# The first mixer's opening in another order, with the second piece of the first weight block's low half subtracted on GpSimd

### What is the reference?

```python
m = silu(c) @ mod_w[l] + mod_b[l]            # six vectors of 1024: shift, scale, gate, ...
h  = rms_norm(x, norm1_g[l]) * (1.0 + sc1) + sh1
hc = rms_norm(ctx, norm1_g[l]) * (1.0 + csc1) + csh1
q, k, v, ua, va = split_proj(h @ w_in)       # w_in: 1024 x 1792
kc, vc = split(hc @ w_in[:, Q_W:Q_W + 2 * KV_W], 2)
attn = window_attention(q, k, v, kc, vc, sink)
mix  = chunk_gmlp(ua, va, w_s, b_s)
y = concatenate([attn, mix]) @ w_out
x = x + g1 * y
```

### What was edited?

In the opening SP now loads first only the 136 columns of the constants that the opening reads (identity and the picking columns); W1 to W8 come ahead of `ctx`, and the rest of the constants behind halves 0 to 2. W11 is issued in the opening. The context is neither squared, normalised, turned nor copied there, and PE no longer multiplies chunks 0 and 1 there. ACT casts W8 in two pieces of 1024 columns, each followed by four columns of `x_high`. DVE subtracts the first piece and GpSimd the second one. In the mixer the context is squared (ACT), normalised (DVE), turned (`turn_context`, PE) and shaped out of PSUM in 16 pieces of 128 x 128 (ACT), and the order on PE, SP, ACT and DVE is another. Of the names of semaphores some are shared with later stages; that changes no order.

```diff
@@ -410,45 +410,47 @@
-def opening(kit, dram, rows, bias, xc, hcT, x_hi, x_lo, junk, sc, gains, first_halves):
+def opening(kit, dram, rows, bias, xc, x_hi, x_lo, sc, gains, first_halves):
...
         def _(sp):
             cols_in.up(sp.dma_start(cols[:], dram["columns"]), 16)
             W.issue(sp, 1)
-            consts_in.up(sp.dma_start(kit.consts[:], dram["consts"]), 16)
+            ident_in.up(sp.dma_start(kit.consts[:, 0:P + 8], dram["consts"][:, 0:P + 8]), 16)
             x_in.up(sp.dma_start(x[:], dram["x"].rearrange("a (t p) d -> p (a t) d", p=P)), 16)
-            W.issue(sp, 3)
+            W.issue(sp, nb + 1)
             xc_in.up(sp.dma_start(xc, dram["ctx"].rearrange("a (t p) d -> p (a t) d", p=P)), 16)
-            W.issue(sp, nb + 1)
+            W.issue(sp, nb + 3)
             rows.begin(sp)
+            consts_in.up(sp.dma_start(kit.consts[:, P + 8:], dram["consts"][:, P + 8:]), 16)
             kit.count("gains_landed").up(sp.dma_start(kit.gains[:], dram["gain_columns"].rearrange("p (v k) -> p v k", k=KD)), 16)
             sp.wait_ge(cleared.sem, 2)
             for dst, _, src in bias:
                 rows.biased.up(sp.dma_start(dst, src), 16)
-            W.issue(sp, nb + 3)
+            W.issue(sp, nb + 4)
 
...
             def turn(j):
                 i, k = jobs[j]
+                pe.wait_ge(ident_in.sem, 16)
                 pe.wait_ge(normed.sem, n0 + i + 1)
-                if j >= 4:
-                    pe.wait_ge(out_x.sem, ox0 + j - 3)
                 for a in range(4):
-                    mm = nc.tensor.transpose(kit.bank[j % 4][:, a * P:(a + 1) * P], normal[i][:, (k + a) * P:(k + a + 1) * P],
-                                             kit.ident)
+                    mm = nc.tensor.transpose(kit.bank[j][:, a * P:(a + 1) * P], h[:, i, (k + a) * P:(k + a + 1) * P], kit.ident)
                 turned.up(mm)
 
             for b in (3, 4, 5):
                 first(b)
-            for j in range(4, 8):
-                turn(j)
             column(0)
             for b in (6, 7):
                 first(b)
             column(1)
-            rows.multiply(pe, 2)
...
+            act.wait_ge(x_in.sem, 16)
+            for i in range(NT):
+                kit.act(nc.scalar.activation(h[:, i], x[:, i], ACT.Square, accum_out=ss[:, 0, i:i + 1]))
+            W.wait(act, nb)
             act.wait_ge(out_x.sem, ox0 + 4)
-            act.wait_ge(ready.sem, r0 + 1)
-            for k in range(KD):
-                high.up(nc.scalar.activation(x_hi[:, k, :], hT[:, k, :], ACT.Identity, bias=sc[:, 0, k, 0:1], scale=gains[:, k, 0:1]))
-            W.wait(act, nb)
-            high_made.up(nc.scalar.copy(first_halves[0], W.ring[:, nb % SLOTS, :]))
+            for i in range(2):
+                high_made.up(nc.scalar.copy(half(first_halves[0], i), half(W.ring[:, nb % SLOTS, :], i)))
+                act.wait_ge(ready.sem, r0 + 1)
+                for k in range(4 * i, 4 * i + 4):
+                    high.up(nc.scalar.activation(x_hi[:, k, :], hT[:, k, :], ACT.Identity, bias=sc[:, 0, k, 0:1],
+                                                 scale=gains[:, k, 0:1]))
...
                 untwist(j)
-            normalise(2)
-            normalise(3)
             part_copy(0)
             part_copy(1)
...
             shape(0)
+            dve.wait_ge(high_made.sem, 1)
+            split.up(nc.vector.tensor_tensor(half(first_halves[1], 0), half(W.ring[:, nb % SLOTS, :], 0),
+                                             half(first_halves[0], 0).bitcast(F32), ALU.subtract))
             for k in range(KD):
                 if k + 1 < KD:
                     shape(k + 1)
                 dve.wait_ge(shaped.sem, k + 1)
                 dve.wait_ge(high.sem, h0 + k + 1)
-                nc.vector.tensor_tensor(x_lo[:, k, :], full[:, k, :], x_hi[:, k, :].bitcast(F32), ALU.subtract)
-            dve.wait_ge(high_made.sem, high_made.n)
-            split.up(nc.vector.tensor_tensor(first_halves[1], W.ring[:, nb % SLOTS, :], first_halves[0].bitcast(F32), ALU.subtract))
+                lowered.up(nc.vector.tensor_tensor(x_lo[:, k, :], full[:, k, :], x_hi[:, k, :].bitcast(F32), ALU.subtract))
+
+        @block.gpsimd
+        def _(pool):
+            pool.wait_ge(high_made.sem, 2)
+            half_split.up(nc.gpsimd.tensor_tensor(half(first_halves[1], 1), half(W.ring[:, nb % SLOTS, :], 1),
+                                                  half(first_halves[0], 1).bitcast(F32), ALU.subtract))
...
-        opening(kit, dram, rows, bias, proj[:, :, 0:D], hcT, x_hi, x_lo, vec[:, 2], shift_scale, gains, (w_hi[0], w_lo[0]))
+        xc = vec[:, 2:4]
+        opening(kit, dram, rows, bias, xc, x_hi, x_lo, shift_scale, gains, (w_hi[0], w_lo[0]))
...
-                W.issue(sp, b0 + 4)
+                W.issue(sp, b0 + 5)
+                rows.fetch_halves(sp, 3)
                 rows.fetch(sp, 2)
-                rows.fetch_halves(sp, 3)
-                W.issue(sp, b0 + 5)
                 rows.fetch_halves(sp, 2)
                 W.issue(sp, b0 + SLOTS)
                 sp.wait_ge(W.multiplied, b0 + 1)
...
+                def first_project():
+                    def as_made(T, k):
+                        if T == 0:
+                            pe.wait_ge(first_lowered.sem, k + 1)
+                            pe.wait_ge((first_split if k < 4 else half_split).sem, 1)
+                    return product(0, bank(0), ready=as_made, steps=[(T, k) for k in range(KD) for T in range(NT)])
+
+                def turn_context():
+                    for j in range(4):
+                        T, k = j // 2, j % 2 * 4
+                        pe.wait_ge(xc_normed.sem, xn0 + T + 1)
+                        for a in range(4):
+                            mm = nc.tensor.transpose(kit.bank[XC_BANKS[j]][:, a * P:(a + 1) * P], xc[:, T, (k + a) * P:(k + a + 1) * P],
+                                                     kit.ident)
+                        xc_turned.up(mm)
+
...
-                kv_done.up(project(0))
-                context().then_inc(W.multiplied, 1)
-                project(1).then_inc(W.multiplied, 1)
-                project(2).then_inc(W.multiplied, 1)
+                kv_done.up(first_project())
+                kv_done.up(project(1))
+                turn_context()
+                kv_done.up(project(2))
+                rows.multiply(pe, 2)
+                context().then_inc(W.multiplied, 3)
                 rows.multiply(pe, 2)
                 turn_weights()
...
                     W.wait(act, b0 + b)
-                    if b == 2:
-                        act.wait_ge(kv_done.sem, kv0 + 1)
+                    if 2 <= b <= 4:
+                        act.wait_ge(kv_done.sem, kv0 + b - 1)
...
                 make_high(1)
-                for k in range(KD):
-                    shaped.up(nc.scalar.activation(hcT[:, k, :], hcT[:, k, :], ACT.Identity, bias=shift_scale[:, 0, k, 1:2],
-                                                   scale=gains[:, k, 1:2]))
-                act.wait_ge(kv_done.sem, kv0 + 1)
-                emptied.up(nc.scalar.copy(proj[:, :, IN_ORDER[0] * BLK:(IN_ORDER[0] + 1) * BLK], bank(0)))
+                act.wait_ge(xc_in.sem, 16)
+                for T in range(NT):
+                    ins = nc.scalar.activation(hcT[:, 4 * T:4 * T + 4, :].rearrange("p k n -> p (k n)"), xc[:, T], ACT.Square,
+                                               accum_out=stat[:, 0, T:T + 1])
+                kit.act(ins)
+                xc_squared.up(nc.scalar.activation(stat[:, 1, 0:NT], stat[:, 0, 0:NT], ACT.Sqrt, scale=1.0 / D, bias=kit.eps))
+                empty(0)
                 make_high(2)
-                act.wait_ge(W.multiplied, b0 + 1)
+                empty(1)
+                for j in range(4):
+                    T, k = j // 2, j % 2 * 4
+                    act.wait_ge(xc_turned.sem, xt0 + j + 1)
+                    for a in range(4):
+                        ins = nc.scalar.activation(hcT[:, k + a, T * P:(T + 1) * P], kit.bank[XC_BANKS[j]][:, a * P:(a + 1) * P],
+                                                   ACT.Identity, bias=shift_scale[:, 0, k + a, 1:2], scale=gains[:, k + a, 1:2])
+                    shaped.up(ins)
+                make_high(3)
+                empty(2)
+                act.wait_ge(W.multiplied, b0 + 3)
                 emptied.up(nc.scalar.copy(kvc[:], kit.bank[4][:, :].rearrange("p (t n) -> p t n", t=2)))
-                make_high(3)
-                empty(1)
-                empty(2)
                 make_high(4)
...
                 make_low(1)
+                dve.wait_ge(xc_squared.sem, q0 + 1)
+                kit.dve(nc.vector.reciprocal(stat[:, 2, 0:NT], stat[:, 1, 0:NT]))
+                for T in range(NT):
+                    xc_normed.up(nc.vector.tensor_scalar(xc[:, T], xc[:, T], stat[:, 2, T:T + 1], None, ALU.mult))
+                make_low(2)
                 rows.accumulate(dve, 3)
-                make_low(2)
```

(4 more changed lines are left out.)

58 lines of the change are left out of this document (31 added, 27 removed).

### What does the profiler show before the change?

One profiled execution on the slowest core, in us unless ns is written; L12 is line 12 of the kernel. 1 busy time (PEld: TensorE's weight loads), 2 busy tenths in 40 slices (PEclk: granted clock), 3 DMA queues, 4 the chain that ended last, 5 costly groups with the idle time before them and its releaser, 6 DMA issues. The chain is left out here.

```text
span 2685.7 us, 35259 instructions
## 1 busy us (share of the span) xinstructions
PE 2368.8 (88%) x12931; PEld 1574.4 (59%) x12932; DVE 1851.2 (69%) x3447; ACT 1218.2 (45%) x2591; POOL 640.2 (24%) x547
## 2 busy tenths in 40 slices
PE   6988778888888988888778799999999998968999
PEld 4774333443334444343332278898888887856887
DVE  4768776678567776867765566675666666797665
ACT  3433434444445544444434454456445444445543
POOL 0003444453444444455544300000000000003000
PEclk9999999999999999999999999999999999988999
DMA  9799999999999999999999945542555554312553
GB/s 390 282 385 418 404 427 427 422 427 426 424 404 412 389 423 414 426 427 427 427 423 425 427 158 187 187 157 95 184 185 179 188 187 167 104 50 112 186 185 114
DMA packets 121706, 811.27 MB, mean 302 GB/s; under 512 B 15713, under 2 KB 18825, under 8 KB 26584
## 3 DMA queue, kind: packets, MB, share of 16 engines
q0 software_dynamic: 74160, 540.05, 48.2%
q1 hardware_dynamic: 47400, 269.32, 27.9%
HBM read 807.12 MB, written 1.15 MB: 301 GB/s over the span
## 5 line engine op out<-in xcount | busy, mean ns | idle before, releaser
L1451 PE MATMUL bank<-rows,diag 128*128 128x512 f32 (+1 forms) x2060 | 995.2, 620 | 216.3 <-ACT diag L1607 215.9
L1849 DVE CUSTOM_DVE_ANT_0 rows<-rows,h 128x1024 f32<-128x1024 f32 (+1 forms) x512 | 620.0, 1224 | 360.4 <-DMA rows<-in_peer_rows,idx 354.4
L1451 PEld LDWEIGHTS bank<-rows,diag 128*128 128x128 f32 (+1 forms) x2060 | 371.5, 194 | 743.0 <-ACT diag L1607 421.8
L1330 POOL DMA_INDIRECT rows<-in_peer_rows,idx x512 | 604.7, 1181 | 747.3 <-PE bank L1451 685.9
L1598 ACT ACTIVATE picks<-picks 128x1 f32<-128x1 f32 (+1 forms) x512 | 103.3, 202 | 638.9 <-DVE picks L1849 618.3
L2194 PE MATMUL bank<-hT_pair,halves 128*128 128x512 f32 x864 | 307.2, 398 | 0.4 <-DVE hT_pair L2072 0.4
L2195 PE MATMUL bank<-hT_pair,halves 128*128 128x256 f32 x864 | 242.2, 280 | 0.0
L1607 ACT ACTIVATE diag<-const_table,picks 128x128 f32<-128x128 f32 (+1 forms) x512 | 205.5, 401 | 48.0 <-ACT picks L1602 1.1
L2128 DVE TENSOR_TENSOR halves<-weight_ring,halves 128x2048 fp32r<-128x2048 f32 x73 | 167.0, 2288 | 72.3 <-ACT halves L2123 72.1
L2194 PEld LDWEIGHTS bank<-hT_pair,halves 128*128 128x128 f32 x864 | 162.3, 188 | 40.8 <-DVE hT_pair L2072 1.0
L1363 PE MATMUL bank<-halves_b,halves_a 128*128 128x256 f32 x912 | 171.5, 330 | 0.6 <-issue 0.6
(11 more groups left out here) (592 smaller groups left out, 3761.8 us busy)
## 6 DMA issues: line engine op xcount, KB each, us to landing
weight_ring<-in_ffn_w_gate SPq DMA_DIRECT2D x44, 1024.0 KB, 5.0
weight_ring<-in_ffn_w_up SPq DMA_DIRECT2D x44, 1024.0 KB, 4.8
weight_ring<-in_ffn_w_down SPq DMA_DIRECT2D x44, 1024.0 KB, 4.8
mod_ring<-in_mod_w SPq DMA_DIRECT2D x16, 1024.0 KB, 8.8
weight_ring<-in_peer_w_q SPq DMA_DIRECT2D x16, 1024.0 KB, 9.5
half_ring<-in_mod_w SPq DMA_DIRECT2D x24, 512.0 KB, 6.9
rows<-in_mod_w SPq DMA_DIRECT2D x12, 1024.0 KB, 9.1
weight_ring<-in_attn_w_in SPq DMA_DIRECT2D x12, 1024.0 KB, 4.8
```

Of the source, the lines that this page charges most:

```text
L1330: nc.gpsimd.indirect_dma_start(ring[:, s], None, dram["peer_rows"], bass.IndirectOffsetOnAxis(ap=idx[:, T, n:n + 1], axis=0)).then_inc(row ...
L1451: mm = nc.tensor.matmul(bank[:, :], diag[0:n, j % DIAG_SLOTS], ring[0:n, j % ROW_SLOTS, D + half * 512:D + (half + 1) * 512], start=(j in ...
L1849: dotted.up(nc.vector.tensor_tensor_reduce(out=ring[r, s, 0:D], in0=ring[r, s, 0:D], in1=its_h, scale=1.0, scalar=0.0, op0=ALU.mult, op1=A ...
```

### How fast was the old version?

| | us |
|---|---|
| median of 3 runs | 2689.07 |
| lowest and highest run | 2686.43, 2693.46 |
| span of the profiled execution | 2685.7 |
| opening, until PE starts the mixer | 0 to 43.54 |
| p0, context, p1, p2, chunks 2 and 3, `turn_weights` and p3, chunks 4 and 5 | 43.54 to 83.56 |
| start of p4 | 83.56 |

### Faster or slower?

Change in run time: +0.24%.

| | before | after |
|---|---|---|
| median of 19 runs, us | 2688.84 | 2696.71 |
| ratio of the runs compared | | 1.0024, 95% interval 1.0016 to 1.0032 |
| span of the profiled execution, us | 2685.7 | 2694.2 |
| start of the mixer, S | 43.54 | 39.88 |
| start of p4 | 83.56 | 91.26 |

The change costs 0.24%, some 6.5 us: inside the bound of 0.3% and inside the range, but three times the 2.0 that was forecast. One of the 19 executions after the change took 6741.48 us and is left out of the ratio; the record does not show why. The mixer starts 3.66 earlier, and p4, forty microseconds on, 7.70 later, where the forecast's own bounds for p4 went from 1.1 earlier to 4.1 later (those of S with those of p0). The profiled executions end 8.5 apart.

The account below looks back on a forecast made before the run. The DMA queue, then the ACT and DVE tail, bound the opening; the full queue makes p4 2.0 later despite an earlier mixer. Sum: 2685.7 + 2.0 + 3.4 = 2691.1 us, range 2683.5 to 2698.5.

Parts of the forecast that it names:

- S: Opening's end, when the mixer starts: taken as 38.5, bounds 36.15 and 39.75, against 43.54 before.
- What bounds: Opening: DMA queue, then the ACT and DVE tail; in the mixer PE hardly stands still and the queue is full until 78 us.
- The late fetch: Mixer: SP can fetch chunk 2 only after chunk 0 is multiplied behind p2, at S + 22.7; before, the fetch was out at 45.54.
- the hole: Opening's loads: one step of 3.70 instead of 2.44, an unexplained 1.26; the value taken for S assumed it gone.
- the upper of the four cases: Opening's end: S 36.15 or 37.4 without GpSimd holding DVE, 38.5 or 39.75 with it; 39.75 keeps the hole too.
- From S to p4: Mixer up to p4: chunk 5 lands at S + 46.15, p4 starts at S + 47.1, 85.6 against 83.56 before.
- the 3.8 of waiting: Between S and p4: PE waits 3.8 for chunks 2 and 3, `ws1` or chunk 4.
- 8.75 x 2.44 = 21.35: Queue from the fetch of chunk 2 through chunk 5: 8.75 blocks of 1024 KB at 2.44 us each, before p4.
- Costed at nothing: Context's squares, normalisation and shaping (6.4) in the mixer, and the constants' later loading, are covered and cost nothing.
- GpSimd's first call: Opening's subtract, two rivals: first call dear, 2692.5 or 2693.8, chance 0.06; code there late, e.g. 2715, chance 0.07.
- PE's order alone: Rival, mixer: queue not binding, p4 at S + 43.3, 4.1 to 1.7 earlier, 2685.0 to 2687.4; chance 0.20.
- Later stages: Rival, behind p4: first gathers fall into step otherwise, over 8 us either way; chance 0.07 (0.03 faster, 0.04 slower).

Follow-up runs that it names:

- e11_late_alone: Kernel before, with chunks 0 and 1 multiplied behind p2 and chunks 2 and 3 requested behind halves 3 to 5; ratio 1.0051, p4 at 99.50.
- e9_ahead: Changed kernel with chunks 0 and 1 in the opening, `turn_weights` behind p3, and chunk and W13 requests ahead of those that wait; ratio 0.9993, p4 at 81.44.
- e1_turn_late: Changed kernel with PE's transposes of the token mixing's weights behind p3 instead of ahead of it; ratio 1.0018, p4 at 90.50.
- e5_queue: e4_chunks_opening with W13 requested ahead of halves 6 and 7, and halves 3 and 4 accumulated ahead of p3's low part; ratio 1.0008, p4 at 85.55.
- e2_chunks_early: Changed kernel with chunks 0 and 1 multiplied between p0 and p1, and chunks 2 and 3 requested ahead of halves 3 to 5; ratio 1.0028, p4 at 91.99.
- e4_chunks_opening: Changed kernel with chunks 0 and 1 requested ahead of the context and multiplied in the opening, chunks 2 and 3 requested ahead of halves 3 to 5; ratio 1.0018.
- e10_ahead_dve: e9_ahead with DVE instead of GpSimd subtracting the second piece of the first block; ratio 0.9992, p4 at 80.89.

### Why the prediction came out as it did

**What bounds: right.** p4 and the time go together over all eleven runs and the change: p4 from 2.7 earlier to 15.9 later, the ratio from 0.9992 to 1.0051, and what each ratio makes of 2689 us lies within 2.3 us of that run's shift of p4. So the ground lost is lost before p4, and what the opening gained was given back in waiting for the queue. The late fetch as cause is shown from both sides: `e11_late_alone` puts it into the kernel before, and `e9_ahead`, which brings the requests forward, takes the loss away. Of the 9.82 that `e9_ahead` wins at p4 against the change, 1.93 are PE's work on the two chunks that went back to the opening.

**S: the upper bound, not the value taken.** GpSimd held DVE and the hole stayed, so the upper of the four cases, 39.75, was the right one; measured 39.88. W8 was there at 29.84, for 29.75. That the sum fits so closely is in part luck: the hold was 2.03 and not 2.36, and DVE's subtract began 0.35 after the first half cast (30.88 to 31.23), because the columns were ready only at 30.86 and the first shaping came ahead of it, a term that the sum lacks. Taking 38.5 was 1.4 too early. The new waits for single columns gave nothing, as said: PE's first matmul came after 9.52 of waiting for the barrier.

**From S to p4: the mechanism right, the sizes too small.** Forecast S + 47.1, measured S + 51.4. p0 took 8.49 for 8.3, chunk 0 was multiplied by S + 22.8 and chunk 2 asked for at S + 22.97, as worked out. In the changed kernel PE waits once on this way, for `ws1`, and not for chunk 4 or 5 (89.40 has no idle time). So the 51.4 is the 43.3 of PE's order, 0.2 more for p0, the wait of 5.56, and what came behind it at a granted clock of 0.50: `turn_weights` took 0.8 longer (1.62, 78.19 to 79.81, in place of 0.85) and p3 1.6 longer (7.55, 79.81 to 87.36, in place of 5.93, 73.74 to 79.67); these make 51.5. The two terms that failed are the 3.8 of waiting, which was 5.6, and the price of the low clock behind a wait, which the forecast put at nothing and which was 2.4.

The wait was longer because the queue's term, "8.75 x 2.44 = 21.35" with 2.0 for its start, was too small. `e1_turn_late`, where PE does wait for chunk 5, shows by how much: from the request at 62.48 to that chunk's product at 88.64 it took 26.16 where 23.35 was forecast, 2.8 more. The windows of that run:

```profile
64.80:86.40 21.60, 16.54 (x138) 13.78 (x141) 13.89 (x18) 6.73 (x8) 0.00 (x0) 0.97 1.01 408
86.40:88.64 2.24, 1.76 (x17) 0.42 (x13) 0.00 (x0) 0.00 (x0) 0.00 (x0) 0.50 0.15 60
```

The full queue moved 408 GB/s, where 2.44 us for 1024 KB is 430; at 408 the 8.75 blocks take 22.5, an estimate, 1.1 more than forecast. And PE began chunk 5 some 2 us after the full flow had ended, for which the sum had no term. Which transfers were slower is not shown. That `ws1` could only be asked for behind the context's product (70.79) was not the limit in the changed kernel: the queue was full then with what stood ahead (shares of 1.00 and 1.05 at 70 to 78). In `e5_queue`, with its hole at 66 to 70, it was.

**What the forecast did not see** is that one early request is not enough. SP asks in order, and the change also moved the accumulation that half 6 waits for. My own expectations for `e2_chunks_early` and `e4_chunks_opening` failed on this.

**Costed at nothing: right.** The context's shaping took 5.71 on ACT and ended at 60.5, ahead of `context` at 63.59; its transposes took 1.91 on PE.

**The rivals.** GpSimd's first call was neither dear nor late: 2.63, started 0.08 after the cast that it waits for. By the Trainium skill, GPSIMD Engine Reference, section 2.1 "Instruction dispatch", a first call of freshly loaded code costs about 6 us; the runs here show none of that in a call ahead of which POOL had been idle for 33.52. When its code was loaded is not in the trace. PE's order alone carried only once every request stood early (`e9_ahead`), and there at the figure of the forecast. Later stages: in the profiles the delay was 7.70 at p4, 6.52 at the first gather (206.85 to 213.37) and 8.5 at the end, and by the ratio it is 4.3 to 8.6; whether they give back part can't be told.

**What stays open.** Why the hole of 3.7 to 3.8 us lies between the sixth and seventh block; why the full queue moved 408 GB/s in `e1_turn_late` where 1024 KB in 2.44 us make 430; and whether `e9_ahead` and `e10_ahead_dve` are faster than the kernel before, which the scatter hides.
